# Transposed tokens, a token-major first feed-forward slab and an earlier last weighting in a fused two-block model kernel

### What is the reference?

```python
def hybrid_layer(x, positions, norm_g, w_in, ...):
    hn = rms_norm(x, norm_g[0])
    ...  # projections hn @ w_in, two attentions, gates
    mixed = (gate[..., :D_MODEL] * y_nsa + gate[..., D_MODEL:] * y_sb) @ w_out
    x = x + rms_norm(mixed, norm_g[1])
    hf = rms_norm(x, norm_g[2])
    ff = jnp.square(jax.nn.relu(hf @ w_ff1)) @ w_ff2
    return x + rms_norm(ff, norm_g[3])

def _moe(h, grp_w, grp_b, exp_w, exp_b, w_gate, w_up, w_down):
    ...  # group and expert choice, two experts for each token
        hid = jax.nn.silu(xb @ w_gate[e]) * (xb @ w_up[e])
        return (hid @ w_down[e]) * wt[:, None]
```

### Which lines change?

- The identity matmuls of the experts' tokens and of the residual's initialisation become transposes in the same banks; the zero-giving matmuls ahead of the latter are gone.
- In the last pair of the second expert stage, VectorE no longer splits the whole first hybrid slab ahead of the weighting: ScalarE makes the high parts in four pieces, VectorE one low piece ahead of the weighting and three behind it. The hybrid parameters are loaded ahead of the expert loop. Fillers there drop from 2 to 1 and from 6 to 1; the second half's transposes follow the projection's seventh step (k = 6), not the sixth.
- In each hybrid layer both first column halves of the output are squared and scaled before the second ones. The first half's transposes move into the output projection, six fillers are gone, and the next slab's split is cut into four pieces between the steps.
- The first feed-forward slab is computed token-major, half by half, with ReLU and row scale in one VectorE instruction, squared on ScalarE and transposed back behind the first chunk of the next slab.

```diff
+        def ysq_at(i, stage, b, h):
+
+            return 8 * i + 4 * stage + (2 * h + b if stage == 0 else 2 * b + h) + 1
...
+                if l == 1:
+                    sp.dma_start(lpars.rearrange("p (a n) -> p a n", a=2), lparams_in.rearrange("a p n -> p a n")).then_inc(inputs_in, 16)
...
-                        if not last:
+                        if last:
+                            s, v = raw_landed(0, J_SBV)
+                            act.wait_ge(s, v)
+                            act.wait_ge(sems["gu_mm"], 2 * i + 4)
+                            for q in range(4):
+                                act.activation(hi_flat(0, J_SBV)[:, q * 1024:q * 1024 + 1024], raw_of(0, J_SBV)[:, q * 1024:q * 1024 + 1024],
+                                               ACT.Copy).then_inc(whi_ready, 1)
+                        else:
...
+                def row_stats(b):
+                    link(act.activation(junk[0], x_tok[:, b, :], ACT.Square, accum_out=ss[:, 4 + b:5 + b]))
+                    act.activation(rs[:, 4 + b:5 + b], ss[:, 4 + b:5 + b], ACT.Sqrt, bias=eps, scale=1.0 / D).then_inc(cstd_ready, 1)
+
+                def row_square(b):
+                    act.wait_ge(f1_ev, 32 * i + (1, 4)[b])
+                    act.activation(sqb[:, b, :], sqb[:, b, :], ACT.Square).then_inc(ffh_ready, 2)
+
                 table_for(ACT.Sqrt)
-                for b in range(QT):
-                    post(i, 0, b)
-                for b in range(QT):
-                    pre_hi(i, 1, b)
-                for b in range(QT):
-                    ins = act.activation(junk[0], x_tok[:, b, :], ACT.Square, accum_out=ss[:, 4 + b:5 + b])
-                    link(ins)
-                act.activation(rs[:, 4:6], ss[:, 4:6], ACT.Sqrt, bias=eps, scale=1.0 / D).then_inc(cstd_ready, 1)
+                post_half(i, 0, 0, 0)
+                post_half(i, 0, 1, 0)
+                post_half(i, 0, 0, 1)
+                pre_hi(i, 1, 0)
+                post_half(i, 0, 1, 1)
+                row_stats(0)
+                pre_hi(i, 1, 1)
+                row_stats(1)
+                row_square(0)
+                row_square(1)
                 act.wait_ge(qss_mm, 10 + i + 1)
                 act.activation(rB, ps[:, 0, 0:NX], ACT.Copy).then_inc(rb_ready, 1)
-                for m in range(FF // P):
+                for b in range(QT):
+                    act.wait_ge(ht_mm, TURNED0 + 2 * i + b + 1)
+                    act.activation(ff_hi[:, 0:4, b * P:b * P + P], ps[:, 1 + b, :].rearrange("p (c t) -> p c t", c=4), ACT.Copy).then_inc(rt_ev, 1)
+                for m in range(4, FF // P):
...
-                        ins = pe.matmul(ps[:, tok_bank(l, q), b * P:b * P + P], htile(n, 4 * c + b), ident, start=False, stop=b == 3)
+                        ins = pe.matmul(ps[:, tok_bank(l, q), b * P:b * P + P], htile(n, 4 * c + b), ident, start=False, stop=b == 3, is_transpose=True)
...
-                        for c in range(2):
-                            pe.matmul(ps[:, 4 + 2 * t + c, :], selT[:, 0:P], y_hi[:, 0:512], start=True, stop=False)
                         for k in range(KC):
-                            pe.matmul(ps[:, 4 + 2 * t + k // 4, (k % 4) * P:(k % 4 + 1) * P], xT[:, 0, k, t * P:t * P + P], ident, start=False, stop=False)
+                            pe.matmul(ps[:, 4 + 2 * t + k // 4, (k % 4) * P:(k % 4 + 1) * P], xT[:, 0, k, t * P:t * P + P], ident,
+                                      start=k % 4 == 0, stop=False, is_transpose=True)
...
-                    spin(2, 3)
+                    spin(1, 3)
...
-                        if k == (5, 7)[i] and between is not None:
+                        if k == (6, 7)[i] and between is not None:
...
-                    spin(6, 0)
+                    spin(1, 0)
...
                 for b in range(QT):
                     for k in range(KC):
+                        if b == 1 and k == 6:
+                            turn_x(i, 1, 0)
                         ins = three_tok(y_out(1, b), hi[:, k, :], lo[:, k, :], tok(mix_hi, k, b), tok(mix_lo, k, b), k == 0, k == KC - 1)
                     ins.then_inc(out_mm, 1)
-                turn_x(i, 1, 0)
-                spin(6, 4)
+
+                def first_hidden(b):
+                    hi, lo = take(i, J_FF)
+                    for k in range(KC):
+                        pe.wait_ge(h_ready, 5 * KC + KC * (4 * i + 2 + b) + k + 1)
+                        ins = three_tok(ps[:, 4 + b, :], hi[:, k, :], lo[:, k, :], tok(hn_hi, k, b), tok(hn_lo, k, b), k == 0, k == KC - 1)
+                    ins.then_inc(f1_mm, 2)
+
+                def turn_hidden(b):
+                    pe.wait_ge(ffh_ready, 32 + 32 * i + 2 * b + 2)
+                    for c in range(4):
+                        ins = pe.transpose(ps[:, 1 + b, c * P:c * P + P], sqb[:, b, c * P:c * P + P], ident)
+                    ins.then_inc(ht_mm, 1)
+
+                first_hidden(0)
                 turn_x(i, 1, 1)
+                first_hidden(1)
 
                 def hidden(n, j):
                     hi, lo = take(i, J_FF + n)
@@ -2089,24 +2132,18 @@
                         return three(ps[:, 4 + c, 0:NX], hi[:, k, c * P:c * P + P], lo[:, k, c * P:c * P + P], hn_hi[:, k, :], hn_lo[:, k, :],
                                      k == 0, k == KC - 1)
 
-                    together = 3 if j == 0 else 0
-                    for k in range(KC if together else 0):
-                        pe.wait_ge(h_ready, 5 * KC + KC * (4 * i + 3) + k + 1)
-                        for c in range(together):
-                            ins = part(c, k)
-                            if k == KC - 1:
-                                ins.then_inc(f1_mm, 1)
-                    if j == 0:
-                        pe.wait_ge(r_diag, 2 * i + 2)
-                        for b in range(QT):
-                            ins = pe.matmul(ps[:, 0, b * P:b * P + P], ones[:, :], dg[:, b, :], start=True, stop=True)
-                        ins.then_inc(qss_mm, 1)
-                    for c in range(together, 4):
-                        if j >= 1:
-                            pe.wait_ge(f1_ev, 32 * i + 4 * j + c - 3)
+                    for c in range(4):
+                        pe.wait_ge(f1_ev, 32 * i + 4 * j + c - 3)
                         for k in range(KC):
                             ins = part(c, k)
                         ins.then_inc(f1_mm, 1)
+                        if j == 1 and c == 0:
+                            pe.wait_ge(r_diag, 2 * i + 2)
+                            for b in range(QT):
+                                ins = pe.matmul(ps[:, 0, b * P:b * P + P], ones[:, :], dg[:, b, :], start=True, stop=True)
+                            ins.then_inc(qss_mm, 1)
+                            for b in range(QT):
+                                turn_hidden(b)
 
                 for n, (w, j) in enumerate(FF_ORDER):
                     if w == 1:
-                        hidden(n, j)
+                        if j >= 1:
+                            hidden(n, j)
...
-                        split_both(0, J_SBV)
+                        low_piece(0, J_SBV, 0)
...
+            def low_piece(i, j, q):
+
+                a, b = q * 1024, q * 1024 + 1024
+                dve.wait_ge(whi_ready, q + 1)
+                ins = dve.tensor_tensor(lo_flat(i, j)[:, a:b], raw_of(i, j)[:, a:b], hi_flat(i, j)[:, a:b].bitcast(F32), ALU.subtract)
+                if q == 3:
+                    ins.then_inc(split_dve, 1)
...
                 split_both(i, J_FF)
-                for b in range(QT):
-                    post(i, 0, b)
-                for b in range(QT):
-                    pre_lo(i, 1, b)
-                dve.wait_ge(cstd_ready, 1 + i + 1)
-                link(dve.reciprocal(rs[:, 4:6], rs[:, 4:6]))
+                def row_root(b):
+                    dve.wait_ge(cstd_ready, 1 + 2 * i + b + 1)
+                    link(dve.reciprocal(rs[:, 4 + b:5 + b], rs[:, 4 + b:5 + b]))
+
+                def row_relu(b):
+                    dve.wait_ge(f1_mm, 32 * i + 2 * b + 2)
+                    dve.tensor_scalar(sqb[:, b, :], ps[:, 4 + b, :], 0.0, rs[:, 4 + b:5 + b], ALU.max, ALU.mult).then_inc(f1_ev, (1, 3)[b])
+
+                post_half(i, 0, 0, 0)
+                post_half(i, 0, 1, 0)
+                post_half(i, 0, 0, 1)
+                post_add(i, 0, 0)
+                split_piece(i, J_FF + 1, 0)
+                pre_lo(i, 1, 0)
+                post_half(i, 0, 1, 1)
+                post_add(i, 0, 1)
+                split_piece(i, J_FF + 1, 1)
+                row_root(0)
+                pre_lo(i, 1, 1)
+                split_piece(i, J_FF + 1, 2)
+                row_relu(0)
+                row_root(1)
                 for b in range(QT):
                     dve.tensor_scalar(dg[:, b, :], ident, rs[:, 4 + b:5 + b], None, ALU.mult).then_inc(r_diag, 1)
-                split_both(i, J_FF + 1)
-
-                dve.wait_ge(rb_ready, i + 1)
```

(27 more changed lines are left out.)

### What does the profiler show before the change?

The page is one execution under the profiler, slowest core; times in us unless marked ns, Lnnn a source line. Parts: engine busy times, 40 slices in busy tenths (PEclk is TensorE's granted clock), DMA queues, the critical chain, the costliest instruction groups (busy, mean ns, idle before and its releaser), DMA issues.

```text
span 2269.9 us, 32009 instructions
## 1 busy us (share of the span) xinstructions
PE 2156.5 (95%) x12624; PEld 1413.0 (62%) x12624; DVE 1096.5 (48%) x1977; ACT 599.9 (26%) x1200; POOL 12.7 (1%) x20
## 2 busy tenths in 40 slices
PE   7999999999898899899999999989999999999998
PEld 4744654444343347564444444478989988998997
DVE  5677541111010136532222222267888777788876
ACT  4446532112121123531111111123430012443001
POOL 0000000000000010000000000000000000000000
PEclk9999999999999999999999999999999999999999
DMA  8189169998999993229999999952345546234552
GB/s 346 75 361 423 72 249 378 384 376 361 430 379 429 429 392 150 112 75 394 430 428 429 428 429 427 429 219 106 128 167 185 186 155 255 103 124 174 189 194 101
DMA packets 49134, 629.93 MB, mean 278 GB/s; under 512 B 5776, under 2 KB 6800, under 8 KB 11536
## 3 DMA queue, kind: packets, MB, share of 16 engines
q1 hardware_dynamic: 44000, 611.30, 66.1%
q10 hardware_dynamic: 2880, 9.44, 1.0%
q0 software_dynamic: 2160, 7.87, 0.9%
HBM read 614.42 MB, written 14.16 MB: 277 GB/s over the span
## 4 chain that ended last, share of the span: by engine, by line
PE 72%; DMA 14%; DVE 9%; ACT 2%; issue 2%; SPq 1%; POOL 0%; ACTq 0%; POOLq 0%; DVEq 0%
PE ps L1777 10%; PE ps L1721 7%; PE ps L1252 7%; PE ps L1253 7%; PE ps L1254 7%; DMA ring<-in_ex_gate 6%; DMA ring<-in_ex_up 6%; PE ps L1793 4%; PE ps L1854 3%; PE ps L1855 3%; PE ps L1856 3%; PE ps L1679 3%; PE ps L1752 2%; PE ps L1599 1%; PE ps L1275 1%
## 5 line engine op out<-in xcount | busy, mean ns | idle before, releaser
L1254 PE MATMUL ps<-hn_hi,w_lo 128*128 128x256 f32 x992 | 281.1, 283 | 0.0
L1777 PE MATMUL ps<-ring,E 128*64 128x512 f32 x1152 | 261.0, 610 | 20.2 <-DMA ring<-in_ex_up 18.4
L1721 PE MATMUL ps<-ring,E 128*64 128x512 f32 x1024 | 226.4, 594 | 5.7 <-DMA ring<-in_ex_gate 4.3
L1777 PEld LDWEIGHTS ps<-ring,E 128*64 128x64 f32 x1152 | 87.8, 141 | 190.0 <-issue 188.0
L1254 PEld LDWEIGHTS ps<-hn_hi,w_lo 128*128 128x128 f32 x992 | 190.8, 192 | 0.0
L2592 DVE TENSOR_TENSOR E<-E,ps 128x512 f32<-128x512 f32 x18 | 12.4, 688 | 358.5 <-PE ps L1777 358.5
L1721 PEld LDWEIGHTS ps<-ring,E 128*64 128x64 f32 x1024 | 75.3, 137 | 141.1 <-issue 139.4
L1252 PE MATMUL ps<-hn_hi,w_hi 128*128 128x256 f32 x512 | 145.9, 285 | 2.4 <-DVE hn_lo L2718 2.4
L1253 PE MATMUL ps<-hn_lo,w_hi 128*128 128x256 f32 x512 | 145.6, 284 | 0.0
L2686 DVE TENSOR_TENSOR w_lo<-ring,w_hi 128x4096 fp32r<-128x4096 f32 x32 | 141.6, 4425 | 1.1
L1008 ACT ACTIVATE hT<-ps 128x512 f32<-128x512 f32 x70 | 42.0, 599 | 375.2 <-PE ps L1679 375.2
(11 more groups left out here) (539 smaller groups left out, 3808.5 us busy)
## 6 DMA issues: line engine op xcount, KB each, us to landing
ring<-in_ex_down SPq DMA_DIRECT2D x64, 2048.0 KB, 14.7
ring<-in_ex_gate SPq DMA_DIRECT2D x64, 2048.0 KB, 16.9
ring<-in_ex_up SPq DMA_DIRECT2D x64, 2048.0 KB, 15.9
ring<-in_w_layer SPq DMA_DIRECT2D x56, 2048.0 KB, 8.4
ring<-in_w_static SPq DMA_DIRECT2D x33, 2048.0 KB, 16.0
y_rows<-E ACTq DMA_DIRECT2D x36, 256.0 KB, 8.5
E<-in_w_layer SPq DMA_DIRECT2D x2, 2048.0 KB, 12.7
cat<-in_w_layer SPq DMA_DIRECT2D x2, 2048.0 KB, 17.4
```

The source lines that it names most:

```text
L1254: return pe.matmul(out, lo, xhi, start=False, stop=last)
L1721: ins = pe.matmul(ps[half(u), 2 + w, :], xg[:, k, half(u)], slab(2 * w + u, (KC, DE))[:, k, :], start=k == 0, stop=k == KC - 1)
L1777: ins = pe.matmul(ps[half(u), 2 + w, :], xg[:, k, half(u)], slab(2 * w + u, (KC, DE))[:, k, :], start=k == 0, stop=k == KC - 1)
```

### What were the times without the change?

| what | value |
|---|---|
| median of 3 runs | 2273.71 us (2271.34 to 2275.77) |
| the profiled execution | 2271.59 us, span 2269.9 us |
| TensorE busy | 2156.5 us, 95% |
| VectorE busy | 1096.5 us, 48% |
| ScalarE busy | 599.9 us, 26% |
| chain that ended last | TensorE 72%, DMA 14%, VectorE 9%, ScalarE 2% |
| granted TensorE clock | 0.988 of full speed |

### What was predicted before the run?

TensorE was taken to bound the two hybrid layers, with expert loops waiting for weight slabs; 6 us at the hybrid start, 4 us before the feed-forwards and 2 us from transposes sum to 12 us: 2262 us, range 2257 to 2269.

### Faster or slower?

The kernel needs nearly the same time, 0.48% less.

The kernel with the change takes 2262.14 us (median of 5 runs, 2258.19 to 2265.16) against 2273.64 us before (median of 5, 2271.34 to 2275.77): a ratio of 0.9952, 95% interval 0.9938 to 0.9966. The profiled execution of the change took 2265.16 us, the slowest of its five, and that of the kernel before 2271.59 us, close to the fastest of its five; so the two profiles differ by 6.4 us only, and stretches are compared, not spans.

What follows compares the result with a forecast made beforehand.

Steps and rivals of the forecast that it cites:

- 2 us kept in each feed-forward out of 6.6, 4 us in all: Before each feed-forward: token half 0 starts near 1689.4 us while half 1 is normalised; 2 of 6.6 us kept per layer.
- the wait for the next slab's split: In the feed-forward: the next slab's split, in pieces between the steps, ends near 1704 us, later than TensorE wants it.
- 6 us at the start of the hybrid layer: First hybrid layer: weighting near 1476.4 us instead of 1480.63, projection near 1484.5 instead of 1491.56; next split's wait leaves 6 us.
- The parameter load: Start of the first hybrid layer: loaded earlier, one item within the 6 us gain, with no size of its own.
- The 2 us for the transposes: Token transposes: 48 passes for 96, 6.7 us of TensorE, some 3 more in the residual's initialisation; 2 us count.
- The way to the other side: VectorE late for two slabs per feed-forward, 4 us a layer; router, DMA-bound loop, late ScalarE: 2279 us; chance of slower 0.03.

### Why the prediction came out right, and which steps of it did not

The forecast was 2262 us, from a gain of 12 us: 6 us at the start of the first hybrid layer, 4 us in the two feed-forwards, 2 us from transposes in place of identity matmuls. Measured were 2262.14 us. Two of the three mechanisms stand in the traces, but the exact hit is in part luck: taken part by part, the times came out 1 to 3 us off the terms both ways, with intervals of 2 us and more each way.

- **The main cause of the gain is the overlap in front of the two feed-forwards.** Before, TensorE had only transposes, fillers and a wait between the last output matmul and the first feed-forward matmul, 6.7 us in the first layer; now the first token half's feed-forward starts 0.24 us behind the output projection while VectorE and ScalarE normalise the second half. With this part alone applied to the kernel before, the kernel took 2265.4 us, 7.3 us less than the kernel before by the ratio (0.9968, interval 5.0 to 9.5 us). With this part alone undone in the changed kernel 4.8 us were lost (2265.45 us).
- **2 us kept in each feed-forward out of 6.6, 4 us in all**: this was exact in the trace. Output projection to second product is 52.17 us before and 50.15 after in the first layer, 2.02 us; the wait for the next slab's split, which I took to end near 1704 us, ended at 1702.3 and cost 0.96 us. What the term left out is the clock: in the second layer the old order lost 1.5 us more to a granted clock near 0.5 to 0.6 behind its wait (53.65 us against 52.16), in two of three profiles, which the new order never did. So 5.5 us are shown stretch by stretch; the remaining 1.8 us of the 7.3 stay open, inside the interval.
- **6 us at the start of the hybrid layer**: VectorE's whole split (6.7 us) no longer stands ahead of the last weighting. From the copy of the last expert pair's hidden values to the weighting 13.46 us became 9.75, and from there to the projection 10.93 became 7.95. I had forecast 9.2 and 8.1. The 9.75 us hold two things that I had not counted and that nearly cancel: the pair's last product starts 1.1 us sooner behind the copy, and takes 1.7 us longer at a low clock. The sum is 6.7 us less up to the projection, and 6.0 us less up to VectorE's split of the third slab (36.68 to 30.66) in a second profile of the change, where the clock stayed high over the projection: the stretch gives what I had forecast. The first profile of the change has 4.4 us only, as 1.6 us went to a low clock over the first projection, which the forecast had not counted. In time the term is less sure: with the start alone the kernel took 2268.46 us, a gain of 4.1 us (1.6 to 6.4), and with the start undone in the changed kernel the ratio hardly moved (0.9955 against 0.9952).
- **The parameter load** stood in the forecast as one item beside others, and is a large part of that term. With it back behind the expert loop and the new split order kept, ScalarE and VectorE waited for it until 1484.3 us, the way from the hidden values to the projection was 21.97 us, against 24.39 before and 17.70 in the change, and the time 2266.99 us (0.9978).
- **The 2 us for the transposes are the step that failed in the trace.** TensorE's token work fell from 13.4 to 7.7 us (5.7, where I had reckoned 6.7), yet with the identity matmuls put back the kernel took 2262.81 us (0.9956 against 0.9952, 0.9 us, which the intervals do not tell from 0 or from 2). In the first expert stage the first product starts 23.2 us after the first token matmul either way. In the second it starts 2.0 us sooner, but only after a wait of 3.55 us for the weight queue, where the kernel with the identity matmuls put back waits 1.60, and its first 32 matmuls take 8.67 us in place of 7.09. So the next weight load is issued 0.4 us sooner, not 2.
- **The way to the other side**, VectorE late for two slabs in each feed-forward, did not come: behind the start of the second product the feed-forward takes 157.63 us before and 157.66 after. VectorE's pieces of the split were late once in each layer, by 0.96 us.

What stays open is each part's share of the time, which is known to some 2 us. The eleven profiles differ by up to 4.7 us in the stretch between the two expert stages, where no edit touches an instruction, and the length goes with the mean granted clock there: 148.2 to 149.3 us at 0.95, 146.0 to 146.8 at 0.96 or 0.97, 145.8 to 146.1 at 0.98, 144.6 and 145.1 at 0.99. The changed kernel with the old start had 0.99 and 144.6 us, the two profiles of the change 0.95. In these profiles that hides the 4.6 to 6.2 us by which its start is longer. What sets the clock there is not shown; one profile of a kernel is too few to tell chance from an effect of the change.

### What carries over to other kernels?

Where all tokens pass a normalisation between two products, put the next product's first slab in token-major form: it can then start with half the tokens, and the transposes back cost 1 us here. Before counting shorter TensorE work as time, ask what stands behind it: of 5.7 us saved on transposes, 2.0 us reached the second stage's first product and 0.4 us the next weight load; the rest stood beside other work, became a longer wait or went to a slower clock. When work is moved ahead of a wait, list everything else that the same place waits for: here, without the early parameter load, 2.4 us of the 6.7 were left. And before a difference of a few microseconds is put down to an edit, compare the granted clock in the stretches that the edit does not touch.

### What did the runs show of the hardware?

- **Longer waits were mostly followed by half the clock, but the wait's length alone does not decide.** In the second expert stage 32 matmuls took 8.67 us or more behind waits of 3.1 to 3.6 us and 7.09 us behind waits of 1.3 to 1.6 us, in ten of eleven profiles; the eleventh, of the kernel with the new hybrid start alone, took 8.78 us behind 1.63. In the product of the stage's last expert pair, 32 matmuls too, it was the other way round: 8.78 us behind 0.97 us of waiting in the change, 7.09 us behind 2.03 us in the kernel before. Four matmuls behind the last weighting, at the start of the first hybrid layer (eight records), took 5.40 us behind a wait of 4.12 us in the kernel before, at a granted clock of 0.5 in the window from 1482 to 1484 us, which is the 1.2 GHz level, and 3.70 us behind 0.21 us in the change. All four kernels with the whole split ahead of the weighting show 5.10 to 6.62 us there, the seven others 3.70.
- **The low clock is not the same in every execution.** Over the first projection the change's first profile has seven starts of wide matmuls 0.43 us apart, at a granted clock of 0.56 from 1488.0 to 1491.9 us, and its second the same matmuls 0.23 us apart at 1.00, with the same 1.53 us of waiting ahead of them. In the stretch between the two expert stages, the same instructions took 149.3 us with 13.5 us at a granted clock of 0.50, and 144.6 us with 3.5 us at 0.53.
- **Fillers did not always keep the clock up.** The old order ran 12 filler records (2.76 us) in its gap before the feed-forward and still met the low clock behind it in two of three profiles of the second layer.
